# Experts' matmuls with 128 stationary columns in place of 96, last row tiles swapped

**Profiler page.** How to read it: one execution, slowest core, us unless ns; L and a number is a source line. 1 busy time by engine, 2 the same in 40 slices (tenths; PEclk the granted TensorE clock), 3 DMA queues, 4 the chain that set the end, 5 groups by cost and what they waited for, 6 DMA issues and landing times.

```text
span 1770.1 us, 22501 instructions
## 1 busy us (share of the span) xinstructions
PE 1717.7 (97%) x7815; PEld 1270.8 (72%) x7815; DVE 1530.7 (86%) x1274; ACT 1060.7 (60%) x814; POOL 184.5 (10%) x181
## 2 busy tenths in 40 slices
PE   7999989999988999999999999999999999999977
PEld 6888878878865777777777777777777777777646
DVE  4999998957466999999999999999999999999875
ACT  5222222255265777777777777777777777777544
POOL 1000000000010111211111111111111111111100
PEclk9999999999999999999999999999999999999969
DMA  5333322223477999999999999999999999999551
GB/s 178 96 95 97 98 79 69 75 71 96 146 287 265 367 375 367 364 366 376 364 374 369 371 360 379 371 366 369 370 372 365 366 372 365 377 355 373 187 235 48
DMA packets 110726, 485.63 MB, mean 274 GB/s; under 512 B 11496, under 2 KB 20672, under 8 KB 77344
## 3 DMA queue, kind: packets, MB, share of 16 engines
q1 hardware_dynamic: 102240, 464.88, 70.5%
q0 software_dynamic: 8320, 20.23, 3.6%
q10 hardware_dynamic: 128, 0.03, 0.0%
HBM read 477.10 MB, written 16.78 MB: 279 GB/s over the span
## 4 chain that ended last, share of the span: by engine, by line
PE 94%; DVE 3%; ACT 1%; DMA 1%; issue 1%; ACTq 0%; DVEq 0%; SPq 0%
PE banks L812 35%; PE banks L546 22%; PE banks L832 20%; PE banks L817 5%; PE banks L916 2%; PE banks L804 2%; PE banks L737 1%; PE banks L786 1%; PE banks L795 1%; DVE cv L1422 1%; PE banks L891 1%; PE banks L748 0%; PE banks L670 0%; PE banks L704 0%; PE banks L629 0%
## 5 line engine op out<-in xcount | busy, mean ns | idle before, releaser
L1725 DVE TENSOR_TENSOR lo<-wslot,hi 128x2048 fp32r<-128x2048 f32 x253 | 567.8, 2284 | 31.0 <-ACT hi L1130 31.0
L1130 ACT CAST hi<-wslot 128x2048 fp32r<-128x2048 f32 x252 | 481.9, 1913 | 167.0 <-PE banks L812 114.9
L1730 DVE TENSOR_TENSOR lo<-wslot,hi 128x2048 fp32r<-128x2048 f32 x128 | 292.9, 2290 | 46.4 <-ACT hi L1139 46.4
L1139 ACT CAST hi<-wslot 128x2048 fp32r<-128x2048 f32 x128 | 244.9, 1915 | 110.3 <-PE banks L812 79.2
L812 PE MATMUL banks<-hi,xT_hi 128*96 128x512 f32 x896 | 243.8, 394 | 2.3 <-DVE lo L1725 2.3
L812 PE MATMUL banks<-lo,xT_hi 128*96 128x512 f32 x896 | 243.7, 393 | 0.0
L812 PE MATMUL banks<-hi,xT_lo 128*96 128x512 f32 x896 | 243.4, 393 | 0.0
L962 ACT CAST whi<-raw 128x1024 fp32r<-128x1024 f32 x80 | 83.9, 1053 | 259.9 <-DMA raw<-in_w_in 199.8
L812 PEld LDWEIGHTS banks<-hi,xT_hi 128*96 128x96 f32 x896 | 144.9, 162 | 65.2 <-DVE lo L1725 2.8
L812 PEld LDWEIGHTS banks<-lo,xT_hi 128*96 128x96 f32 x896 | 145.1, 162 | 62.5
L812 PEld LDWEIGHTS banks<-hi,xT_lo 128*96 128x96 f32 x896 | 144.9, 162 | 62.4
(11 more groups left out here) (264 smaller groups left out, 2363.7 us busy)
## 6 DMA issues: line engine op xcount, KB each, us to landing
wslot<-in_w_gu SPq DMA_DIRECT2D x256, 1024.0 KB, 6.9
wslot<-in_w_down SPq DMA_DIRECT2D x128, 1024.0 KB, 7.6
raw<-in_w_in SPq DMA_DIRECT2D x40, 512.0 KB, 3.8
raw<-in_w_in SPq DMA_DIRECT2D x32, 256.0 KB, 3.1
yb<-y_rows SPq DMA_DIRECT2D x4, 2048.0 KB, 10.5
raw<-in_w_ret_out SPq DMA_DIRECT2D x8, 512.0 KB, 3.7
raw<-in_w_conv_out SPq DMA_DIRECT2D x8, 512.0 KB, 3.8
raw<-in_w_o SPq DMA_DIRECT2D x8, 512.0 KB, 3.7
```

What stands on the lines that cost most here:

```text
L1130: nc.scalar.copy(hi[s % 4][:], wslot[s][:]).then_inc(gu_hi, 1)
L1139: nc.scalar.copy(hi[r][:], wslot[GU_SLOTS + r][:]).then_inc(dn_hi, 1)
L1725: V.tensor_tensor(lo[s][:], wslot[s][:], hi[s % 4][:].bitcast(F32), ALU.subtract).then_inc(gu_lo, 1)
L1730: V.tensor_tensor(lo[GU_SLOTS + r][:], wslot[GU_SLOTS + r][:], hi[r][:].bitcast(F32), ALU.subtract).then_inc(dn_lo, 1)
```

**Starting point.**

| | before |
|---|---|
| time, median of 3 runs | 1770.82 us (1769.42 to 1772.29) |
| profiled execution, own time | 1771.86 us |
| its span | 1770.1 us |
| mean granted TensorE clock | 0.985 |
| TensorE matmuls busy | 1717.7 us, 97% |
| weight loads busy | 1270.8 us, 72% |
| VectorE busy | 1530.7 us, 86% |
| ScalarE busy | 1060.7 us, 60% |
| chain that ended last | PE 94%, DVE 3%, ACT 1%, DMA 1% |
| of it at L812, L832, L817, L804 | 35%, 20%, 5%, 2% |
| data moved | 485.63 MB, 274 GB/s |

**Computes.**

```python
hf = rms_norm(x)                                  # 512 x 1024
top_logit, top_idx = lax.top_k(hf @ w_router + b_router, 4)
top_w = softmax(top_logit)
# for every expert e, on the tokens that chose it:
gu = xe @ w_gu[e] + b_gu[e]                       # 1024 -> 2048
gate = minimum(gu[:, :1024], 7.0)
up = clip(gu[:, 1024:], -7.0, 7.0)
act = (up + 1.0) * gate * sigmoid(1.702 * gate)
y = act @ w_down[e] + b_down[e]                   # 1024 -> 1024
# y * top_w is summed over a token's four experts and added to x
```

**Patch.** The activations of an expert are stored as eight row tiles of 96 columns, one after the other. A matmul now takes 128 columns from the start of its row tile: its own 96 and the first 32 of the next tile. The product's rows 96 to 127 are written to the accumulation bank and never read. The last tile (number 7) has nothing behind it and stays at 96 columns, so the order of tiles 6 and 7 is swapped in both accumulations, and a matmul with 128 columns is the one that ends them. The slot of step 6 holds the weight rows of tile 7 and the other way round. The bias matmul takes 128 columns too: the selector of 96 columns and the 32 columns of a small table stored behind it.

```diff
+ROW_TILE = (0, 1, 2, 3, 4, 5, 7, 6)
...
-        sel = at("sel", 18.25, [P, CAP], F32R)
-        sel_col = at("sel_col", 18.625, [P, NE])
+        sel_wide = at("sel_wide", 18.25, [P, P], F32R)
+        sel, sel_col = sel_wide[:, 0:CAP], sel_wide[:, CAP:P]
...
+        def stationary(a, kt):
+            wide = P if kt < CT - 1 else CAP
+            return a[:].rearrange("p k c -> p (k c)")[:, kt * CAP:kt * CAP + wide], wide
...
-                    src = gu_w[bass.ds(e, 1), s].rearrange("o p n -> (o p) n")
+                    src = gu_w[bass.ds(e, 1), ROW_TILE[s]].rearrange("o p n -> (o p) n")
...
                 for b in range(4):
-                    nc.tensor.matmul(bank[b][0:CAP, :], sel[:], b_gu[:, b * NCOL:(b + 1) * NCOL],
+                    nc.tensor.matmul(bank[b][:], sel_wide[:], b_gu[:, b * NCOL:(b + 1) * NCOL],
                                      start=True, stop=False)
...
                         for a, w in terms:
+                            cols, wide = stationary(a, ROW_TILE[s])
                             for b in range(4):
-                                mm = nc.tensor.matmul(bank[b][0:CAP, :], a[:, s, :], w[:, b * NCOL:(b + 1) * NCOL],
+                                mm = nc.tensor.matmul(bank[b][0:wide, :], cols, w[:, b * NCOL:(b + 1) * NCOL],
                                                       start=False, stop=False)
...
-                    for kk in range(2):
+                    for kk in (0, 1) if r < 3 else (1, 0):
                         kt = 2 * r + kk
                         for i, (a, w) in enumerate(((actT_hi, hi[r]), (actT_hi, lo[GU_SLOTS + r]), (actT_lo, hi[r]))):
+                            cols, wide = stationary(a, kt)
                             for n2 in range(2):
-                                mm = nc.tensor.matmul(bank[4 + n2][0:CAP, :], a[:, kt, :],
+                                mm = nc.tensor.matmul(bank[4 + n2][0:wide, :], cols,
                                                       w[:, kk * D + n2 * NCOL:kk * D + (n2 + 1) * NCOL],
-                                                      start=(kt == 0 and i == 0), stop=(kt == CT - 1 and i == 2))
+                                                      start=(kt == 0 and i == 0), stop=(kt == CT - 2 and i == 2))
...
-                nc.gpsimd.tensor_copy(sel[:], sel_col[:, bass.ds(e, 1)].to_broadcast([P, CAP])).then_inc(sel_ready, 1)
+                nc.gpsimd.tensor_copy(sel, sel_col.bitcast(F32)[:, bass.ds(e, 1)].to_broadcast([P, CAP])).then_inc(sel_ready, 1)
```

More of the change, by code:

```diff
@@ L1674, in _ @@
             V.tensor_scalar(nmax, top[:, :, 0], -1.0, None, ALU.mult).then_inc(lg_ready, 1)
-            V.tensor_tensor(sel_col[:], ident[:, 0:NE], ident[:, NE:2 * NE], ALU.add).then_inc(sel_col_ready, 1)
+            V.tensor_tensor(sel_col, ident[:, 0:NE], ident[:, NE:2 * NE], ALU.add).then_inc(sel_col_ready, 1)
             dve.wait_ge(count_done, 1)
```

**Estimate beforehand.** The prediction took TensorE's matmul pace to bound the expert loop: 4.7 ns on 130 matmuls per expert gave 19.6 us over 32, cut to 18 us for alternating widths, hence 1753 us, between 1748 and 1767.

**After the run.** Change in run time: +0.16%.

The kernel after takes 1773.71 us (median of 18 runs, 1772.66 to 1775.27), the kernel before 1771.04 us in the same job. The ratio is 1.0016, with a 95% interval of 1.0009 to 1.0022: slower by 2.7 us, a small loss clear of the noise, where a gain of 18 us was forecast. The profiled execution's span is 1772.4 us, at a mean granted clock of 0.984.

A forecast was written before the change was run, and what follows sets the result against it.

The forecast's parts named there:

- The pace of TensorE sets the time in the expert loop: Expert loop: TensorE busy 100.00 of 100.00 us, so the pace of successive matmuls sets the time; no work is removed.
- width brings 4.7 ns on each of 130 matmuls, 19.6 us in all: Expert matmuls widened to 128 columns: about 4.7 ns saved each, 0.61 us per expert, 19.6 us over 32.
- the alignment that goes with it: Stationary columns: alignment accompanying the width, named in brackets as a possible cause of the faster pace; no size of its own.
- Neighbouring traffic doesn't explain the difference: 128-column matmuls: with the DMA share at 1.01 they still started about 222 ns apart, within one count of 226.
- VectorE and the DMA keep up with a faster TensorE: Expert loop: xT_lo ready at 955.40, needed at 957.65; DMA needs little over 370 GB/s, 422 seen; twelve slots absorb any lack.
- The longer load costs nothing: Weight loads of 128 columns: 188 against 162 ns long, yet the pitch was shorter; the 19.6 us included no cost for this.
- The other side: Expert matmuls: pitch follows column starts (every 384 bytes), not number; 1 ns lost on 4,160 matmuls, about 1775 us; slower 0.05.

**Why the prediction was wrong.**

The main cause of the outcome: with 128 stationary columns the matmuls followed one another at 226.7 ns only where the load started a multiple of 256 bytes into its buffer, and at about 232.5 ns where it started 128 bytes past one. Half of the eight row tiles, stored 384 bytes apart, start so. With the loads at even tiles alone (the odd tiles left out, an even one read in place of each) the kernel took 1756.3 us, with the loads at odd tiles alone 1779.9 us, and with the tiles stored 512 bytes apart and all work done 1756.6 us, against 1770.9 us before in the same job. The buffers start 64 bytes past a multiple of 256 in a partition, so by address the 226.7 ns come at 64 bytes past a multiple of 256 and the 232.5 ns at 192 bytes past one.

The change put 84 gate and up matmuls of an expert at 128 columns, 48 at good starts (tiles 0, 2, 4 and 6) and 36 at bad ones (tiles 1, 3 and 5). Even tiles gained 57 ns per expert there, odd ones lost 63. An even tile also gained less than it could, since the pace took several matmuls to settle after an odd one: tile 2 took 2757 ns instead of the 2720 that it took with even starts alone.

Point by point:

- **The pace of TensorE sets the time in the expert loop.** Right. TensorE was busy 100.00 of 100.00 us in every kernel measured, and the time of each went with the time per expert: 35.50, 35.59, 35.04, 35.80 and 35.38 us for 1771.0, 1773.7, 1756.3, 1779.9 and 1767.0 us.
- **With 128 columns a matmul comes every 226.0 ns, with 96 every 231.7 or 230.7, so width brings 4.7 ns on each of 130 matmuls, 19.6 us in all.** This is the step that failed. The numbers were read rightly, but the rows compared two parts of the kernel that differed in two things, width and start: all of the projection's stationary columns start at multiples of 512 bytes. The prediction itself named "the alignment that goes with it", and then the sum counted the gain as if the alignment went along with the width in the changed code, where the step between tiles stayed 384 bytes. With width alone the measured sum was 87 ns more per expert and not 610 ns less. The 4.7 ns were also a little large: between starts of matmuls the steady pace was 230.8 ns in gate and up and about 231 ns in down before, and 226.7 ns at best, which is 4.1 to 4.3 ns.
- **Neighbouring traffic doesn't explain the difference.** Right: at the DMA share of 0.99 and 375 GB/s the matmuls ran at 226.7 ns once they were wide and well placed.
- **VectorE and the DMA keep up with a faster TensorE.** Right, as far as tested by a kernel 14.3 us faster than before: between 545 and 1640 us TensorE waited once for VectorE, for 2.3 us, as it did before, and never for the DMA.
- **The longer load costs nothing.** This was a part of the sum that stood at nothing, and it was wrong by a small amount. In a run of matmuls of 512 columns a load of 188 ns did not show, as the 226.7 ns with wide loads at good starts prove; behind a small transpose it did. After each of the two groups of transposes the first step grew from 286 to 319 ns and from 291 to 314 ns, 56 ns per expert or 1.8 us in all. The loads are 188 against 162 ns long, 26 ns more. By the Trainium skill, "TensorE: Matmul & The Clock Gate", section "LDWEIGHTS (loading the stationary operand)", a load's time goes with its columns P, about P / 1.2 ns; as an estimate from it, 32 columns more make 27 ns. The trace agrees on the difference, not on the whole length, which is longer by about 81 ns at either width.
- **The other side: the time between matmuls follows from the start of the columns and not from their number, about 1775 us.** Of the cases named this was the nearest to what came, at 1773.7 us, though for two of its parts differently: not the start alone but width and start together give the fast pace, and the wide loads at bad starts were a nanosecond or two slower than narrow ones (2796 against 2775 ns for twelve). That its time came within 1.3 us is luck: it was worked out from 1 ns on every wide matmul, and the measured loss is what was left of gains on even tiles, losses on odd ones and the exposed loads. A slower kernel had been given a chance of 0.05; a second difference that the prediction had already named deserved far more, since the diff keeps the tiles 384 bytes apart.

Even with every tile at a good start the kernel gained less than the 19.6 us of the sum: 14.3 us. After the transposes it took nine matmuls in gate and up (four of the bias among them) and ten in down before 226.7 ns were reached, the exposed loads took 56 ns per expert, and the settled pace gained 4.1 to 4.3 ns and not 4.7.

**What to carry to other kernels.**

When two groups of rows differ in pace, list all in which the operands differ (width, start address, step, bank) before the difference is given to one of them, and ask which of these the change really moves. In this kernel it paid to store the stationary tiles a multiple of 256 bytes apart, so that all start like the even tiles did, and to pad them to 128 columns; with the placement alone it gained 0.2%, with the width alone it lost 0.16%, with both it gained 0.8%. The step between tiles isn't enough to go by: the byte address at which the buffer itself starts counts as well, since stepping by a multiple of 256 bytes from a bad start keeps every tile at a bad one (1779.9 us with odd tiles alone). Look that address up, and try a second one. Count the loads that follow short matmuls apart: here 26 ns more of load made the first step behind them 23 to 33 ns longer.

**What the runs showed of the hardware.**

The time from one matmul of 512 columns to the next, at the clock of 1.00 and in steady state, by width and start of the stationary columns (4-byte elements), counted from the start of a buffer that itself starts 64 bytes past a multiple of 256 in the partition:

| stationary columns | start on a multiple of 256 bytes (address 64 past one) | 128 bytes past one (address 192 past one) |
|---|---|---|
| 128 | 226.7 ns | 232.5 ns |
| 96 | 230.0 ns (all tiles on multiples of 512) | not run by itself; 230.4 and 231.2 ns on even and odd tiles in turn |

From the second to the seventh gate and up step, the time for twelve matmuls repeats within 2 ns from expert to expert, except with odd starts alone, where it varies by up to 15 ns; a chance meeting with the DMA or another engine would hardly be so regular. Starts on multiples of 768 bytes did as well as those on multiples of 512. Which part of the load reacts to the start isn't shown. Only addresses 64 and 192 bytes past a multiple of 256 were measured in long rows of matmuls, so it is open whether a true multiple of 256 is as fast as 64 bytes past one, and what other offsets do.

The Trainium skill, "SBUF — State Buffer", section "Operand start alignment", asks that an operand start on a multiple of its element size, as a matter of what is allowed and not of speed. The runs keep to that everywhere; they show that among such starts the pace of loads and matmuls still differs by 5.8 ns in 232.5.
